# Gathering the two halves of a PEER expert row by separate transfers

**Profile.** The page is one execution under the profiler, slowest core; times in us unless marked ns, Lnnn a source line. Parts: engine busy times, 40 slices in busy tenths (PEclk is TensorE's granted clock), DMA queues, the critical chain, the costliest instruction groups (busy, mean ns, idle before and its releaser), DMA issues.

```text
span 2019.8 us, 18405 instructions
## 1 busy us (share of the span) xinstructions
PE 1586.5 (79%) x4844; PEld 903.4 (45%) x4844; DVE 1374.7 (68%) x3352; ACT 389.7 (19%) x690; POOL 806.9 (40%) x618
## 2 busy tenths in 40 slices
PE   5989999877888787778888886777767776666776
PEld 4867888673444453444444442233223332222322
DVE  4269943437787877666666677766677777676666
ACT  3343233313453111111111110000000110000000
POOL 3333434323343556444444444343333443333342
PEclk9999999989998898888888898888888888888888
DMA  3212222569888886888988899998999999898897
GB/s 115 91 63 73 99 89 94 197 242 379 330 320 342 312 339 263 347 346 346 355 352 348 348 352 382 379 354 351 376 377 372 359 379 355 349 360 349 353 380 317
DMA packets 94135, 602.58 MB, mean 298 GB/s; under 512 B 10352, under 2 KB 12784, under 8 KB 28528
## 3 DMA queue, kind: packets, MB, share of 16 engines
q0 software_dynamic: 73728, 536.90, 67.4%
q1 hardware_dynamic: 20336, 64.88, 9.1%
HBM read 599.65 MB, written 2.10 MB: 298 GB/s over the span
## 4 chain that ended last, share of the span: by engine, by line
PE 50%; DVE 21%; issue 13%; DMA 12%; ACT 2%; DVEq 1%; POOL 1%; SPq 0%; POOLq 0%; ACTq 0%
PE banks L729 30%; DMA arena<-in_uv,eidx 10%; DVE arena L1408 7%; PE banks L490 6%; PE banks L492 6%; PE banks L491 6%; DVE ireg L1417 3%; PE banks L661 1%; DMA arena<-in_x 1%; DMA arena<-in_w_units 1%; ACT kiT L972 1%; DVE tokmaj L1408 1%; DVE maskreg L1408 1%; PE banks L564 1%; DVE kiT L1408 1%
## 5 line engine op out<-in xcount | busy, mean ns | idle before, releaser
L729 PE MATMUL banks<-arena,ireg 128*128 128x512 f32 x2048 | 1034.2, 665 | 384.1 <-DVE ireg L1417 383.9
L1060 POOL DMA_INDIRECT arena<-in_uv,eidx x512 | 571.6, 1116 | 863.3 <-PE banks L729 667.4
L729 PEld LDWEIGHTS banks<-arena,ireg 128*128 128x128 f32 x2048 | 431.1, 215 | 958.5 <-issue 599.1
L1408 DVE CUSTOM_DVE_ANT_0 arena<-arena,tokmaj 128x1024 f32<-128x1024 f32 x288 | 339.2, 1221 | 55.2 <-DMA arena<-in_uv,eidx 45.6
L972 ACT ACTIVATE kiT<-kiT 128x4 f32<-128x4 f32 (+1 forms) x131 | 26.9, 205 | 1139.2 <-DVE kiT L1408 1139.2
L1003 POOL TENSOR_TENSOR w_lo<-arena,w_hi 128x1024 fp32r<-128x1024 f32 x61 | 148.7, 2438 | 236.4 <-ACT w_hi L757 236.4
L1417 DVE TENSOR_SCALAR ireg<-cst,kiT 128x128 f32<-128x128 f32 x512 | 155.0, 378 | 61.3 <-ACT kiT L972 43.3
L1435 DVE TENSOR_TENSOR arena<-banks,arena 128x1024 f32<-128x1024 f32 x32 | 39.2, 1224 | 220.9 <-PE banks L729 220.9
L490 PE MATMUL banks<-x_hi,w_hi 128*128 128x512 f32 x328 | 128.7, 392 | 0.0
L492 PE MATMUL banks<-x_hi,w_lo 128*128 128x512 f32 x328 | 127.7, 389 | 0.0
L491 PE MATMUL banks<-xn_lo,w_hi 128*128 128x512 f32 x328 | 127.6, 389 | 0.0
(11 more groups left out here) (194 smaller groups left out, 1755.4 us busy)
## 6 DMA issues: line engine op xcount, KB each, us to landing
arena<-in_w_units SPq DMA_DIRECT2D x105, 512.0 KB, 3.3
arena<-in_uv,eidx POOLq DMA_INDIRECT x512, 8.8
arena<-in_x SPq DMA_DIRECT2D x4, 512.0 KB, 7.3
arena<-in_x SPq DMA_DIRECT2D x1, 2048.0 KB, 13.9
out_h<-arena SPq DMA_DIRECT2D x1, 1536.0 KB, 5.3
vreg<-in_keys_t SPq DMA_DIRECT2D x8, 128.0 KB, 9.3
arena<-in_rows SPq DMA_DIRECT2D x1, 512.0 KB, 15.0
kreg<-in_rows SPq DMA_DIRECT2D x1, 512.0 KB, 10.0
```

What stands on the lines that cost most here:

```text
L729: ins = pe.matmul(banks[:, 4 + 2 * pair + s, :], diag[:, k % DIAGS, :], slots[:, slot(k), D + s * 512:D + (s + 1) * 512], start=(k == 0), ...
L1060: pool.indirect_dma_start(slots[:, slot(k), :], None, uv, bass.IndirectOffsetOnAxis(eidx[:, i % 2, k:k + 1], 0)).then_inc(row_in[slot(k)], 16)
L1408: dve.tensor_tensor_reduce(out=dotjunk(i, k), in0=slots[:, slot(k), 0:D], in1=token, scale=1.0, scalar=0.0, op0=ALU.mult, op1=ALU.add, acc ...
```

**Starting point.**

- time, median of 3 runs: 2018.11 us (2009.79 to 2020.08)
- the profiled execution's span: 2019.8 us
- its mean granted TensorE clock: 0.892
- TensorE busy: 1586.5 us (79%)
- VectorE busy: 1374.7 us (68%)
- GpSimd busy: 806.9 us (40%)
- first and last gather begin: 433.1 us, 1996.0 us
- software DMA queue: 73,728 packets, 536.90 MB
- DMA engines, 1400 to 1600 us: 0.92 busy, 368 GB/s
- DMA engines, 1600 to 1800 us: 0.90 busy, 358 GB/s

**Reference program.**

```python
def peer_layer(xn, peer_wq, peer_k1, peer_k2, peer_u, peer_v):
    def block(xc):                       # 128 tokens
        ...
        top_s, pos = lax.top_k(cand, PEER_TOPK)
        eidx = jnp.take_along_axis(cidx, pos, axis=-1)
        g = jax.nn.softmax(top_s, axis=-1)
        ue = peer_u[eidx]
        ve = peer_v[eidx]
        act = jax.nn.gelu(jnp.einsum('td,thkd->thk', xc, ue).astype(jnp.float32), approximate=False)
        return jnp.einsum('thk,thkd->td', (g * act).astype(ve.dtype), ve)
```

**Change tried.** The table with U and V side by side becomes two tables. Each step has two gathers of 1,024 floats per token: the U half waits for the dot product that read the slot's U half 8 steps earlier, the V half as before for TensorE. GpSimd asks for the U half of step k + 4 just ahead of the V half of step k, across iterations too. The dot product waits for the U half, and TensorE has a new wait for the V half ahead of each step.

```diff
+U_LEAD = 4
...
+            def gather_u(r, i, k):
+                n = i * PTOP + k
+                if n >= RING:
+                    pool.wait_ge(dot_done, r * PTOP + (n - RING + 1))
+                    pool.nop(nofuse=True)
+                pool.indirect_dma_start(slots[:, slot(k), 0:D], None, u_rows,
+                                        bass.IndirectOffsetOnAxis(eidx[:, i % 2, k:k + 1], 0)).then_inc(u_in[slot(k)], 16)
+
             def experts(r, i):
-                pool.wait_ge(r_done, r + (i + 1))
+                if i == 0:
+                    pool.wait_ge(r_done, 1)
+                    for k in range(U_LEAD - 1):
+                        gather_u(r, 0, k)
+                    pool.wait_ge(k_done, PH)
+                    pool.wait_ge(xn_ready, 1)
+                    gather_u(r, 0, U_LEAD - 1)
                 for k in range(PTOP):
-                    if i == 0 and k == 3:
-                        pool.wait_ge(k_done, PH)
-                        pool.wait_ge(xn_ready, 1)
+                    if k + U_LEAD < PTOP:
+                        gather_u(r, i, k + U_LEAD)
+                    elif i < ITERS - 1:
+                        if k + U_LEAD == PTOP:
+                            pool.wait_ge(r_done, r + (i + 2))
+                        gather_u(r, i + 1, k + U_LEAD - PTOP)
                     pool.wait_ge(row_free, r * PTOP + (i * PTOP + k + 1))
                     pool.nop(nofuse=True)
-                    pool.indirect_dma_start(slots[:, slot(k), :], None, uv,
-                                            bass.IndirectOffsetOnAxis(eidx[:, i % 2, k:k + 1], 0)).then_inc(row_in[slot(k)], 16)
+                    pool.indirect_dma_start(slots[:, slot(k), D:], None, v_rows,
+                                            bass.IndirectOffsetOnAxis(eidx[:, i % 2, k:k + 1], 0)).then_inc(v_in[slot(k)], 16)
...
                 for k in range(PTOP):
+                    pe.wait_ge(v_in[slot(k)], r * 32 + 16 * (2 * i + k // RING + 1))
                     pe.wait_ge(diag_done, r * PTOP + (i * PTOP + k + 1))
...
-                            dve.wait_ge(row_in[slot(k)], r * 32 + 16 * (2 * i + k // RING + 1))
+                            dve.wait_ge(u_in[slot(k)], r * 32 + 16 * (2 * i + k // RING + 1))
...
-        "uv": np.concatenate([a["peer_u"], a["peer_v"]], axis=1),
+        "u_rows": a["peer_u"],
+        "v_rows": a["peer_v"],
```

More of the change, by code:

```diff
@@ L108, in leave, with build @@
         self.count, self.var = self.start + trips * self.per, None
-def build(nc, x, w_units, keys_t, uv, consts, params, rows, out):
+def build(nc, x, w_units, keys_t, u_rows, v_rows, consts, params, rows, out):
     with ExitStack() as ctx:
@@ L346, in build @@
         r_done = sem("r_done")
-        row_in = [sem(f"row_in{s}") for s in range(RING)]
+        u_in = [sem(f"u_in{s}") for s in range(RING)]
+        v_in = [sem(f"v_in{s}") for s in range(RING)]
         dot_done = sem("dot_done")
@@ L466, in _ @@
             out_blocks = out.rearrange("(b p) d -> p b d", p=P)
-            sp.wait_ge(row_in[slot(PTOP - 1)], 16 * ITERS * PTOP // RING)
+            sp.wait_ge(v_in[slot(PTOP - 1)], 16 * ITERS * PTOP // RING)
             sp.wait_ge(acc_free, 2 + PH * (NT - 1))
```

**Predicted.** GpSimd was to become the bound at 52.0 us per iteration against 48.8: 32 x 3.2 us is 102 us, less 20 us for the dots' shorter waits, so 2018 + 82 = 2100 us, range 1990 to 2190.

**Outcome.** Slower: a run takes 2.1% more time than it did.

The changed kernel takes 2060.01 us (2055.81 to 2060.77, 4 runs) against 2015.05 us before (4 runs): ratio 1.0207, 95% interval 1.0179 to 1.0235. By the ratio it is 2.1% slower, about 42 us on 2018; the two medians as they stand differ by 45 us. The profiled execution spans 2054.0 us, 34.2 us more than the one before.

A forecast was written before the change was run, and what follows sets the result against it.

The forecast's parts named there:

- An issue costs per row, not per byte: On GpSimd, issuing a gather was taken to cost by rows, so halving the row saves nothing: 1.24 us with gap.
- 48.6 us of issue per iteration, 52.0 with the subtractions, against 48.8 now, 32 times 3.2 us: GpSimd per iteration: 8.5 slow issues beside dots, 23.5 others in 29.1 us, plus 3.4 us subtractions; 102 us lost in all.
- The weight subtractions add 3.4 us: On GpSimd, weight subtractions with their wait, 38.2 + 69.5 us, were to add 3.4 us to each iteration.
- Earlier U rows return at most 80 us, I take 20: VectorE's dots wait 46.1 and 32.4 us for rows; some 80 us at most could return, 20 us were taken off.
- Twice the packets could add to the loss: Half-size rows mean twice the packets on DMA engines about 90% busy; possible extra loss, in the range's upper end.
- Issues stay near 1.24 us beside the dots: Rival: 32 issues take 39.7 us, GpSimd keeps slack, 80 us return: about 1950 us; chance 0.20 faster by over 0.5%.

**Why the prediction was wrong in size and right in direction.**

The forecast was 2100 us, 82 us slower, with GpSimd as the new limit; measured was 2060 us, 42 us slower.

**The main cause: GpSimd, which issues the gathers, is full from iteration 6 on.** With 32 instead of 16 gathers per iteration its waits for free slots fell from 410 us to some 20 us in the 790 us from 1190 us on, and the late iterations (14 to 31) run at GpSimd's pace, 46.5 us for 45.9. In iterations 6 to 13 those waits fell from 125.2 to 17.7 us, and an iteration takes 54.0 us for 51.4. With half the bytes per gather the late iterations stayed at 46.4 us in the execution profiled, although the mean busy share of the DMA engines fell from 0.96 to 0.63; with a quarter of the gathers, and of their bytes, left out they took 45.3 us and the whole kernel 1984 us. At half the bytes, where waits for rows hardly count, 16 gathers took 0.9754 of the time before and 32 split ones 1.0065 of it: twice the gathers cost 1.0065 - 0.9754 = 3.1 points, 63 us, some 6 us either way by the intervals. That includes whatever the extra gathers hold up behind them on GpSimd, the weight subtractions among them.

**"An issue costs per row, not per byte": right that it is not per byte.** The median issue is 938 ns for rows of 8 KB before, 938 and 937 ns for 4 KB after, 949 ns for 2 KB. All gathers had 128 rows, so a price per row was not tested. The Trainium skill, "DMA: Bandwidth & Descriptors", section "Anatomy of one DMA — SWDGE (gpsimd) path", calls descriptor generation small and variable. What the trace shows is the whole instruction: a gather of 128 rows holds GpSimd for 0.94 us alone, and the measurement decides.

**"48.6 us of issue per iteration, 52.0 with the subtractions, against 48.8 now, 32 times 3.2 us": the step that failed, 102 us for a measured 63.** It failed twice. Eight or nine issues per iteration were priced at the slowest row seen beside a dot product of VectorE, 1.99 us. Those that begin later in a dot take less: the 361 issues that began under a dot took 1.47 us on average, the other 663 took 0.96. All 1,024 together were 1164.9 us busy and 292.3 us of gaps, 45.5 us per iteration in place of 48.6. And the sum compared means over all iterations. With 45.5 + 3.4 = 48.9 us it would have come out at nothing, 0.1 us per iteration. By stage the profiles show no loss in iterations 1 to 5, where one takes 56 us and GpSimd has room, 2.65 us each in iterations 6 to 13, and 0.64 us each in iterations 14 to 31.

**"The weight subtractions add 3.4 us": mis-sized as well.** The term spread over 32 iterations what sits in eight, and two thirds of it, 69.5 of 107.7 us, was GpSimd waiting for ScalarE, a wait that is gone in the changed kernel. What it left out: the subtractions go through the same queue as the gathers and now come late, and they run into VectorE's work. TensorE's matmuls wait 28.7 us for them, where no wait is shown before. And 14 of the 16 each held one of VectorE's diagonals (the 128x128 matrices that it builds for TensorE's products) for 1.9 to 3.1 us in place of 0.35, some 30 us in all; before, none held one. With the subtractions replaced by copies on ScalarE the changed kernel took 0.9971 of the time before (2014.5 us) and the kernel before 0.9880 (1990.2 us): the change then costs 0.9%, with intervals of some 0.3 points each way. So about half of its 2.1% hangs on these sixteen instructions.

**"Earlier U rows return at most 80 us, I take 20": the size is borne out.** Asking early gained 0.8 points, 18 us, over the same split without it (2060 against 2078 us). Halving the bytes gave back 2.5% before and 1.4% after, so 1.1 points, 21 us, of what the bytes cost are gone. VectorE's waits for rows fell from 100.3 to 5.5 us, and part of them came back on TensorE, whose matmuls wait 18.7 us for V rows from 500 us on. That 63 us of issues less 21 us of waits make the 42 us is no separate proof: both come from the same four times.

**"Twice the packets could add to the loss": not seen in the late stage.** The share rose from 0.91 to 0.96, yet the pace did not move in the execution in which it was cut to 0.63. Packets at equal bytes were not tested by themselves.

**"Issues stay near 1.24 us beside the dots", the rival: not so.** With the gap, those that began under a dot took 1.77 us on average and up to 2.29 us as before. It would also have needed GpSimd to keep its idle time.

**VectorE's diagonals** grew from 378 to 482 ns on average, 53 us in sum, which nobody foresaw. This is not what twice the issues do to them: with the split alone, and as many issues, they took 392 ns, and the kernel was slower still, 2078 us. It is what GpSimd's subtractions do when they run beside them: all 20 diagonals of over 0.6 us ran beside elementwise work of GpSimd.

Open: how the 21 us of iterations 6 to 13 divide. With the subtractions taken from GpSimd 9.0 us were left. The other 12.2 us can be TensorE's wait for the subtractions or VectorE's held diagonals, and no run held one of them fixed. They do not simply add to the rest: the split without the early request, in which the diagonals were hardly held, lost 19.1 us in these iterations, with VectorE waiting for rows instead.

**What to carry to other kernels.**

Count issues per iteration on the engine that makes them before splitting a transfer: here one gather costs its issuer 1.24 us whether its rows have 8, 4 or 2 KB, and an engine at 40% busy over the span had no room for twice as many in the stages that mattered. Compare such a budget with the iteration stage by stage, and look for what else stands in the same queue: here it came late, and beside other instructions than before. To learn what the waits for data are worth, halve the bytes and leave the instructions alone.

**What the runs showed of the hardware.**

- An indirect gather of 128 rows takes GpSimd 0.94 us with a gap of 0.30 us, whether a row has 2, 4 or 8 KB (medians 949, 937, 938 ns). Begun under VectorE's dot product, which reads two tensors from SBUF, it takes the longer the more of the dot is left: 1.92 us on average in the dot's first 0.15 us, 0.94 us past 1.05 us. Four of the 1,024 took 2.13 us, the longest. The dot keeps its 1.22 us.
- An elementwise instruction on GpSimd can hold one of VectorE until it ends. Each of the 14 diagonals that ran long beside a query subtraction of some 2.4 us ended 0.08 to 0.10 us behind that subtraction.
- The Trainium skill, "SBUF — State Buffer", section "SBUF: two separate sides", says that GpSimd and VectorE share a pair of ports by an exclusive lock: of two instructions that need it the first keeps it to its end, and the other blocks fully. The trace agrees in that a diagonal is held to the end of the subtraction, though 7 of the 14 held ones begin 0.5 to 0.7 us ahead of it in the trace. For gathers beside dots it agrees in part: a gather is slowed by what is left of one dot, but it then got through in 1.99 us while the next dot ran at its 1.22 us.
- A DMA share of 0.96 to 0.97 was not the limit of the late iterations: at 0.63, with half the bytes, they took 46.4 us in place of 46.5, in the one execution profiled.
